# A fifth ring slot for weights, token-major x moved into the two rooms of transposed x, vg weights cut by rows

### What does this kernel compute?

```python
def layer(x, p, pre_g, w_in, sink, ln_g, ln_b, ws, bs, w_out, post_g, w_pe, w_pg):
    h = rms_norm(x, pre_g)
    z = h @ w_in                                   # 2048 x 5632
    q, k, v, g_attn, u, vg, g_gmlp = jnp.split(z, IN_SPLITS, axis=-1)
    q = rope(q.reshape(B, S, N_HEADS, HEAD_DIM))
    k = rope(k.reshape(B, S, N_KV, HEAD_DIM))
    a = window_attention(q, k, v, sink) * jax.nn.silu(g_attn)      # window 128, 8 heads, 2 kv heads
    m = spatial_gating(gelu(u), gelu(vg), ln_g, ln_b, ws, bs) * jax.nn.silu(g_gmlp)
    y = jnp.concatenate([a, m], axis=-1) @ w_out   # 2048 x 2048
    x = x + rms_norm(y, post_g)
    x = x + jax.nn.sigmoid(x @ w_pg) * (p @ w_pe)  # w_pg is 2048 x 2048
```

### What was edited?

The ring has five slots, and so the load of piece n + 4 is issued at the step of piece n. `xtm` is gone. The four token-major blocks of a tile now go through the two rooms of `xs`, in one sequence with the transposed pieces: the four blocks of tile t + 1, then the four pieces of h of tile t + 1, then the four of the residual of tile t. Their loads are issued at steps f = 0, 1, 5, 9 of pg instead of 0, 4, 8, 12; in the first tile at i = 3, 4, 9, 12 of the middle instead of 3, 8, 11, 14, and there the first two pieces of h are loaded at i = 20, 21 instead of 2, 3. Two neighbours in a ring of five are not always side by side, so vg's weights are cut into pieces of 1024 rows by 512 columns: a matmul reads 512 columns of one slot, the first eight of a group from one piece and the last eight from the next, each waited for where it is first read.

```diff
@@ -22,7 +22,7 @@
 UNITS = [(n, g) for g in range(2) for n in range(4)]
 NP = 38
 P_V, P_K, P_Q, P_GA, P_GG, P_VG, P_U, P_WO, P_PG = 0, 1, 2, 6, 10, 14, 18, 22, 30
-SLOTS = 4
+SLOTS = 5
 KEEP = 3
 
 
@@ -111,8 +111,8 @@
                 yield ("qk", t + 1, f // 2)
             if t + 1 < NT and f % 2 == 1 and f >= 3:
                 yield ("pv", t + 1, (f - 3) // 2)
-            if t + 2 < NT and f % 4 == 0:
-                yield ("xtm", t + 2, f // 4)
+            if t + 2 < NT and f in (0, 1, 5, 9):
+                yield ("xsl", "xst", t + 2, (f + 3) // 4)
             if t + 2 < NT and f % 4 == 3:
                 yield ("xst", t + 2, f // 4)
             if f in (5, 9, 13):
@@ -149,17 +149,16 @@
                 yield ("out", t - 1, 3)
             if nxt and i == 2:
                 yield ("tab", t + 1)
-                yield ("xsl", "h", t + 1, 0)
-            if nxt and i == 3:
-                yield ("xsl", "h", t + 1, 1)
-            if t == 0 and i == 3:
-                yield ("xtm", t + 1, 0)
+            if nxt and i in ((20, 21) if t == 0 else (2, 3)):
+                yield ("xsl", "h", t + 1, (i - 20) if t == 0 else (i - 2))
+            if t == 0 and i in (3, 4):
+                yield ("xsl", "xst", t + 1, i - 3)
             if not nxt and i in (2, 3):
                 yield ("xsl", "xres", t, i - 2)
             if t == 0 and i in (7, 10, 13, 16):
                 yield ("xst", t + 1, (i - 7) // 3)
-            if t == 0 and i in (8, 11, 14):
-                yield ("xtm", t + 1, (i - 5) // 3)
+            if t == 0 and i in (9, 12):
+                yield ("xsl", "xst", t + 1, (i - 3) // 3)
             if nxt and i == (17 if t == 0 else 2):
                 yield ("xr", t + 1)
             if nxt and i == (18 if t == 0 else 4):
@@ -325,7 +324,6 @@
         wr = sb("wr", [128, SLOTS, 4096], BF16)
         wpe = sb("wpe", [128, 2, 2048], BF16)
         pT = sb("pT", [128, 2, 512], BF16)
-        xtm = sb("xtm", [128, 2048], F32)
         xs = sb("xs", [128, 2, 2048], F32)
         tab = sb("tab", [128, 1280], F32)
         Bias = sb("Bias", [128, 8, 128], F32)
@@ -362,9 +360,9 @@
         def wslot(n):
             return wr[:, n % SLOTS, :].rearrange("p (k c) -> p k c", k=16)
 
-        def wpair(n):
-            s = n % SLOTS
-            return wr[:, s:s + 2, :].rearrange("p s (k c) -> p k s c", k=16)
+
+        def whalf(n):
+            return wr[:, n % SLOTS, :].rearrange("p (k c) -> p k c", k=8)
 
         def ready(n):
             return (("wcast%d" if first_pass(n) else "wload%d") % (n % SLOTS), n)
@@ -372,8 +370,10 @@
         XS = {}
         XS[("h0",)] = 0
         for t in range(NT):
-            for c in range(4):
-                if t + 1 < NT:
+            if t + 1 < NT:
+                for c in range(4):
+                    XS[("xst", t + 1, c)] = len(XS)
+                for c in range(4):
                     XS[("h", t + 1, c)] = len(XS)
             for c in range(4):
                 XS[("xres", t, c)] = len(XS)
@@ -403,7 +403,7 @@
                             k, f = take("x0f")
                             pe.wait_ge(*at("sq0", 16))
                             for i in range(16):
-                                ins = pe.matmul(psum[k][:, 0:128], lhsT=onesf[:, :], rhs=xtm[:, i * 128:(i + 1) * 128], start=(i == 0),
+                                ins = pe.matmul(psum[k][:, 0:128], lhsT=onesf[:, :], rhs=xs[:, 1, i * 128:(i + 1) * 128], start=(i == 0),
                                                 stop=(i == 15))
                             ins.then_inc(*sig("mm", "x0", 16))
                     elif kind == "bias":
@@ -488,11 +488,11 @@
                         k, f = take(*step)
                         for e in f:
                             pe.wait_ge(*e)
-                        pe.wait_ge(*at(*ready(n)))
-                        pe.wait_ge(*at(*ready(n + 1)))
                         for kc in range(16):
-                            ins = pe.matmul(psum[k][:, :].rearrange("p (s c) -> p s c", s=2), lhsT=hT[:, kc, b * 128:(b + 1) * 128],
-                                            rhs=wpair(n)[:, kc, :, :], start=(kc == 0), stop=(kc == 15))
+                            if kc % 8 == 0:
+                                pe.wait_ge(*at(*ready(n + kc // 8)))
+                            ins = pe.matmul(psum[k][:, :], lhsT=hT[:, kc, b * 128:(b + 1) * 128], rhs=whalf(n + kc // 8)[:, kc % 8, :],
+                                            start=(kc == 0), stop=(kc == 15))
                         ins.then_inc(*sig("mm", *step))
                     elif kind == "qk":
                         t, u = step[1:]
@@ -619,7 +619,7 @@
                                 act.activation(out=sq[:, i % 2, :], in_=ys[:, i, :], func=AF.Square).then_inc(*sig("sq0", i))
                         else:
                             act.wait_ge(*at("xs0", 0))
-                            act.activation(out=xtm[:, :], in_=xs[:, 0, :], func=AF.Square).then_inc(*sig("sq0", 16))
+                            act.activation(out=xs[:, 1, :], in_=xs[:, 0, :], func=AF.Square).then_inc(*sig("sq0", 16))
                     elif kind == "r0":
                         act.wait_ge(*at("eps"))
                         if step[1] == 1:
@@ -637,10 +637,11 @@
                         act.activation(out=esink[:, :], in_=esink[:, :], func=AF.Exp).then_inc(*sig("esink"))
                     elif kind == "xst":
                         t, j = step[1:]
-                        act.wait_ge(*at("xtm", t, j))
+                        n = XS[step]
+                        act.wait_ge(*at("xs%d" % (n % 2), n))
                         if t > 1:
                             act.wait_ge(*at("rcol", t - 1))
-                        act.activation(out=xtm[:, :], in_=xtm[:, :], func=AF.Square, accum_out=col(C_SSQ + j)).then_inc(*sig("xst", t, j))
+                        act.activation(out=xs[:, n % 2, :], in_=xs[:, n % 2, :], func=AF.Square, accum_out=col(C_SSQ + j)).then_inc(*sig("xst", t, j))
                     elif kind == "v":
                         t, pair = step[1:]
                         k = of(*step)
@@ -1088,18 +1089,14 @@
                         n = XS[step[1:]]
                         if n >= 2:
                             sp.wait_ge(*at(*xs_done(n - 2)))
-                        src = (xwin if step[1] == "h" else xres)[step[2], :, 4 * step[3]:4 * step[3] + 4, :]
-                        sp.dma_start(out=xs[:, n % 2, :], in_=src.rearrange("p k t -> p (k t)")).then_inc(*dma("xs%d" % (n % 2), n))
-                    elif kind == "xtm":
-                        t, j = step[1:]
-                        if j > 0:
-                            sp.wait_ge(*at("xst", t, j - 1))
-                        elif t > 1:
-                            sp.wait_ge(*at("xst", t - 1, 3))
+                        if n == 1:
+                            sp.wait_ge(*at("mm", "x0", 16))
+                        if step[1] == "xst":
+                            b = min(4 * step[2] + 1 + step[3], NBLK - 1)
+                            src = xtok[b * 128:(b + 1) * 128, :]
                         else:
-                            sp.wait_ge(*at("mm", "x0", 16))
-                        b = min(4 * t + 1 + j, NBLK - 1)
-                        sp.dma_start(out=xtm[:, :], in_=xtok[b * 128:(b + 1) * 128, :]).then_inc(*dma("xtm", t, j))
+                            src = (xwin if step[1] == "h" else xres)[step[2], :, 4 * step[3]:4 * step[3] + 4, :].rearrange("p k t -> p (k t)")
+                        sp.dma_start(out=xs[:, n % 2, :], in_=src).then_inc(*dma("xs%d" % (n % 2), n))
                     elif kind == "rst":
                         t = step[1]
                         sp.wait_ge(*at("rcol", t))
@@ -1183,6 +1180,12 @@
     return w.reshape(k, 128, n, 256).transpose(2, 1, 0, 3).reshape(n, 128, k * 256)
 
 
+def _halves(w):
+
+    n = w.shape[1] // 512
+    return w.reshape(2, 8, 128, n, 512).transpose(3, 0, 2, 1, 4).reshape(2 * n, 128, 4096)
+
+
 def kernel(x_prompt, x_sample, p_prompt, p_sample, pre_norm_g, w_in, attn_sink, gmlp_ln_g, gmlp_ln_b,
            gmlp_ws, gmlp_bs, w_out, post_norm_g, w_pe, w_pg):
     f = lambda a: np.ascontiguousarray(np.asarray(a, dtype=np.float32))
@@ -1190,7 +1193,7 @@
     cols = [wi[:, 1280:1536], wi[:, 1024:1280], wi[:, 0:1024], wi[:, 1536:2560], wi[:, 4608:5632], wi[:, 3584:4608], wi[:, 2560:3584]]
     by_col = lambda g: f(g).reshape(-1, 128).T
     wm = {
-        "w_all": np.ascontiguousarray(np.concatenate([_pieces(c) for c in cols] + [_pieces(f(w_out[0])), _pieces(f(w_pg[0]))])),
+        "w_all": np.ascontiguousarray(np.concatenate([_halves(c) if i == 5 else _pieces(c) for i, c in enumerate(cols)] + [_pieces(f(w_out[0])), _pieces(f(w_pg[0]))])),
         "w_pe": np.ascontiguousarray(f(w_pe[0]).reshape(2, 128, D).transpose(1, 0, 2).reshape(128, 2 * D)),
         "ws_t": np.ascontiguousarray(f(gmlp_ws[0]).transpose(2, 0, 1).reshape(128, 1024)),
```

### Where does the old version spend its time?

The page is one execution under the profiler, slowest core; times in us unless marked ns, Lnnn a source line. Parts: engine busy times, 40 slices in busy tenths (PEclk is TensorE's granted clock), DMA queues, the critical chain, the costliest instruction groups (busy, mean ns, idle before and its releaser), DMA issues.

```text
span 4793.5 us, 68978 instructions; the slowest of 8 cores (4753.3 to 4793.5 us)
## 1 busy us (share of the span) xinstructions
PE 4610.9 (96%) x22010; PEld 2141.4 (45%) x22010; DVE 1951.1 (41%) x1887; ACT 1595.1 (33%) x2558; POOL 2028.6 (42%) x1731
## 2 busy tenths in 40 slices
PE   7888699899999999999999999999999999999997
PEld 3334244344444444444444444444444444444443
DVE  2434244324443443444434443443444344343532
ACT  2423224133332423324233332423333242332322
POOL 2535336245363443535244263534436344353522
PEclk9999899999999999999999999999999999999999
DMA  8999989968566565756656566565755656565543
GB/s 180 197 185 214 187 209 246 222 223 237 202 185 229 193 197 208 212 195 211 212 193 205 206 197 212 199 198 202 221 201 187 228 191 197 202 216 195 178 172 131
DMA packets 145208, 967.64 MB, mean 202 GB/s; under 512 B 23392, under 2 KB 23392, under 8 KB 29664
## 3 DMA queue, kind: packets, MB, share of 16 engines
q1 hardware_dynamic: 131184, 876.99, 53.3%
q0 software_dynamic: 13392, 84.15, 12.6%
q10 hardware_dynamic: 288, 2.10, 0.1%
HBM read 940.34 MB, written 106.99 MB: 218 GB/s over the span
## 4 chain that ended last, share of the span: by engine, by line
PE 85%; DMA 11%; DVE 1%; issue 1%; POOL 1%; ACT 0%; SPq 0%; DVEq 0%; POOLq 0%; ACTq 0%
PE ps L482 33%; PE ps L592 17%; PE ps L551 15%; PE ps L494 8%; DMA w_s<-sb_wr 4%; DMA sb_wr<-w_s 3%; PE ps L465 2%; PE ps L601 2%; PE ps L453 2%; DMA sb_wr<-w_all 2%; PE ps L507 2%; PE ps L519 1%; DMA sb_ys<-xwin 1%; PE ps L526 1%; DMA sb_rB<-r_s 1%
## 5 line engine op out<-in xcount | busy, mean ns | idle before, releaser
L482 PE MATMUL ps<-sb_hT,sb_wr 128*128 128x512 bf16 x8192 | 1807.3, 381 | 55.9 <-DMA sb_wr<-w_s 49.5
L482 PEld LDWEIGHTS ps<-sb_hT,sb_wr 128*128 128x128 bf16 x8192 | 798.7, 98 | 1008.8 <-issue 79.3
L551 PE MATMUL ps<-sb_am,sb_wr 128*128 128x512 bf16 x4096 | 897.7, 381 | 23.4 <-DMA sb_wr<-w_all 20.8
L592 PE MATMUL ps<-sb_am,sb_wr 128*128 128x512 bf16 x4032 | 911.3, 379 | 0.0
L551 PEld LDWEIGHTS ps<-sb_am,sb_wr 128*128 128x128 bf16 x4096 | 400.0, 98 | 514.1 <-issue 45.3
L592 PEld LDWEIGHTS ps<-sb_am,sb_wr 128*128 128x128 bf16 x4032 | 394.4, 98 | 475.7
L1068 POOL TENSOR_TENSOR sb_acc<-sb_acc,sb_sq 128x512 f32<-128x512 f32 x240 | 322.1, 1342 | 534.2 <-ACT sb_sq L754 532.4
L494 PE MATMUL ps<-sb_wr,sb_hT 128*128 128x512 bf16 x2048 | 455.8, 383 | 31.4 <-DMA sb_wr<-w_all 31.4
L869 DVE SCALAR_TENSOR_TENSOR sb_th<-sb_th,ps 128x512 f32<-128x512 f32 x256 | 175.9, 687 | 756.9 <-ACT sb_th L702 756.9
L1005 POOL TENSOR_TENSOR sb_sA<-sb_sA,sb_tab 128x512 f32<-128x512 f32 x160 | 202.5, 1265 | 590.9 <-ACT sb_sA L667 590.1
L1073 POOL TENSOR_TENSOR sb_ys<-sb_ys,sb_spA 128x512 f32<-128x512 f32 x256 | 324.0, 1266 | 294.0 <-DVE sb_spA L862 152.8
(11 more groups left out here) (112 smaller groups left out, 4042.2 us busy)
## 6 DMA issues: line engine op xcount, KB each, us to landing
sb_wr<-w_s SPq DMA_DIRECT2D x533, 1024.0 KB, 5.9
sb_wr<-w_all POOLq DMA_DIRECT2D x75, 1024.0 KB, 15.2
sb_xs<-xres SPq DMA_DIRECT2D x64, 1024.0 KB, 6.9
yout<-sb_ys SPq DMA_DIRECT2D x64, 1024.0 KB, 6.8
sb_xs<-xwin SPq DMA_DIRECT2D x60, 1024.0 KB, 13.0
sb_xtm<-xtok SPq DMA_DIRECT2D x60, 1024.0 KB, 6.8
w_s<-sb_wr SPq DMA_DIRECT2D x38, 1024.0 KB, 15.5
sb_tab<-tab SPq DMA_DIRECT2D x16, 640.0 KB, 11.0
```

Source lines behind the costliest of these rows:

```text
L482: ins = pe.matmul(psum[k][:, :], lhsT=wslot(n)[:, kc, c0:c0 + 128], rhs=hT[:, kc, 0:512], start=(kc == 0), stop=(kc == 15))
L551: ins = pe.matmul(psum[k][:, :], lhsT=wslot(n)[:, kc, c0:c0 + 128], rhs=am[:, kc, :], start=(i == 0), stop=(i == 15))
L592: ins = pe.matmul(psum[k][:, :], lhsT=wslot(n)[:, kc, c0:c0 + 128], rhs=am[:, kc, :], start=(kc == 0), stop=(kc == 15))
```

### How fast was the old version?

| | us |
|---|---|
| median of 3 runs | 4806.73 |
| lowest, highest | 4802.53, 5104.02 |
| profiled execution | 4795.23 |
| its span on the slowest core (core 1) | 4793.5 |
| its span on the fastest core (core 7) | 4753.3 |
| TensorE busy | 4610.9 (96%) |
| GpSimd busy | 2028.6 (42%) |
| VectorE busy | 1951.1 (41%) |
| ScalarE busy | 1595.1 (33%) |
| read from and written to HBM | 940.34 MB, 106.99 MB |

### What did the forecast say?

TensorE was taken to bound the kernel, with gains only in the first tiles, where DMA engines are 97% busy. From 4807 us, 34 us of waits for weights and 3 of clock come off: 4770 us, range 4735 to 4800.

### What happened to the run time?

The edit hardly moved the run time (-0.49%).

| | before | changed |
|---|---|---|
| median of all runs, us | 4813.59 | 4783.19 |
| lowest, us | 4791.26 | 4772.86 |
| span of the slowest core in the profiled execution, us | 4793.5 | 4772.6 |
| mean span of the eight cores, us | 4774.5 | 4759.4 |
| TensorE busy, slowest core, us | 4610.9 | 4611.1 |

The ratio of the times is 0.9951, with a 95% interval of 0.9936 to 0.9965: about 24 us less. Some executions are disturbed (up to 5694.62 us before and 5437.12 us changed); they pull the medians and are left out of the ratio.

What follows compares the result with a forecast made beforehand.

Steps and rivals of the forecast that it cites:

- Nothing to win in the later tiles: From 1500 to 2100 us TensorE is busy for 599.46 of 600 us, so a fifth slot gains nothing there.
- A third of the 101.7 us of waits for weights: First tiles: TensorE's three main rows of waits for weights, 22 waits, sum to 101.7 us; 34 us of it should go.
- 6.6 us of cover for each wait: First tiles: one more piece in the ring, 32 matmuls at 0.207 us, covers 6.6 us of each wait for weights.
- waits of 14.8 and 16.0 us: First tiles: these long single waits for weights would lose less than half, while short ones could vanish.
- A few us of clock: 480 to 600 us, clock 0.86: 359 matmuls lose 8.6 us, of which perhaps 3 us come back.
- SyncE's stand on squares should mostly go, and pay: SyncE's queue stood 246.5 us for squares of token-major x; two rooms should mostly remove it, and cover pays fully there.
- The way to the other side: First tiles: h's first pieces, asked for late, are delayed by weight prefetch; two or three 15 us stalls give 4840 us.

### Why the prediction held, and where it missed

The prediction was 4770 us, 37 less than before; measured are 24 us less (ratio 0.9951, 0.9936 to 0.9965), with a median of 4783 us, inside its range of 4735 to 4800. The forecast was 37 us = 34 of waits for weights + 3 of clock. The 34 came, and about 12 of them were given back at another wait that the sum put at nothing; the 3 of clock were not seen.

**The main cause.** The fifth slot lets one more piece of weights be on its way, and TensorE's idle time for weights in the first tiles falls from 90.9 to 64.6 us a core (103.3 to 69.0 on the four slower cores, which set the time). With the ring put back to four slots and the rest of the change kept, the kernel took 1.0 of the time before (0.9974 to 1.0026) and waited 84.4 us for weights. Of what was won about 12 us came back at once as a wait for the two PSUM banks of the `Bias` product (6.5 to 18.2 us a core). All waits together fell by 11.6 us a core and the mean span by 15.1; on the four slower cores they fell by 19.0 and the span by 19.8, and this is the part that the time of the slowest core, 24 us less, goes with.

**Nothing to win in the later tiles: right.** From 1500 to 2100 us TensorE is busy for 599.46 of 600 us in both kernels. After 960 us the waits for weights are 4.1 us a core before and 2.5 changed.

**A third of the 101.7 us of waits for weights: right in size, not in the single waits.** The third was a judgement between 6.6 us of cover for each wait and DMA engines that are 97% busy, and that it came so close is in part luck. Measured: 34.3 of 103.3 us on the four slower cores, 33%, and 26.3 of 90.9 us over all eight, 29%. But waits of 14.8 and 16.0 us were to lose less than half. The one of 14.8 us was vg's, and vg's waits (31.4 us on core 1, 21.5 a core) vanished on all cores. It was not the extra piece alone: with four slots, and vg's weights cut by rows, they were already down to 11.6 us a core, while the waits of w_out's matmuls rose from 22.2 to 28.6. What is left came up at the matmuls of the other weights: the transfers of the first 960 us went from 91.5% to 95.3% of the engines, and the bytes had not changed.

**What the sum left out: the give-back at `Bias`.** The prediction took every wait for weights that goes for time that goes. At 127 us it was not so. VectorE made `Bias` only after the load of `w_pe` (weights that TensorE first reads at 426 us), which GpSimd issues after the rope of q and which landed at 155 us, 4 us later than before (24.2 us in flight against 18.5). TensorE came to that point earlier by the weights it no longer waited for, and stood there. At 160 us the changed kernel was 4 us behind the old one, with no wait for weights so far. With VectorE's wait for `w_pe` moved behind `Bias` in the changed kernel this wait was 0.0 us and the ratio 0.9905 (0.9881 to 0.9928). The same move in the kernel of four slots took away 6.5 us of that wait and added 8.5 us of waits for weights. It could be read ahead of the run. In the kernel before, core 1, the wait stood in the list of waits, and `w_pe` on the chain that ended last (start us, us):

```profile
PE ps L507 <- DVE sb_Bias L783: 6.4, 2, 5.9
...
132.84 18.50 DMA sb_wpe<-w_pe
```

**A few us of clock: not seen.** TensorE's busy time on the slowest core is 4610.9 us before and 4611.1 changed; the mean of the eight cores is 4.2 us less, but single cores moved by up to 13 us either way, so 3 us can neither be shown nor ruled out. From 480 to 600 us the granted clock rose from 0.86 to 0.92, but from 120 to 240 us, where the long wait for `Bias` now stands, it was 0.87 against 0.91. That stage in the kernel before, core 1 (us, busy and instructions of PE, PEld, DVE, ACT, POOL, then clock, DMA share, GB/s):

```profile
120.00:240.00 120.00, 99.02 (x436) 43.00 (x435) 57.57 (x61) 54.14 (x84) 63.67 (x63) 0.91 0.99 197
```

Over the eight cores it is the same: 0.88 to 0.92 in the one stage, 0.91 to 0.88 in the other. The clock went with where TensorE stood idle.

**SyncE's stand on squares should mostly go, and pay: wrong twice.** SyncE's stand on the squares of token-major x fell from 243.5 to 173.3 us only. And it was not worth anything: with four slots and two rooms it was 193.6 us and the time was that of before. The stands on weights to store and on the ends of stores paid no more. With the stores taken from a resident tile they fell from 385 to 92 us together, and TensorE waited 80.3 us for weights, more than the 64.6 of the changed kernel. (SyncE stood 49 us for the resident tile itself in that run, so it is no clean test.)

**The way to the other side did not come: late loads of h that stall TensorE.** In neither kernel does TensorE wait for h after the first tile, on any core. The last piece of the second tile's h did land 9 us later, at 321.6 us instead of 312.2, and VectorE was done with it at 328.5 us; TensorE first read it at 343.5. The 4840 us named for this way are two stalls on top of the 4807 us of before; on top of the forecast they would give about 4800.

**What sets the waits that are left.** Mostly the traffic of the first tiles, above all the loads with a cast. With half of each of these left out in tiles 1 and 2 the waits for weights fell to 32.4 us and the mean span by 42 us. With 22 MB of other transfers left out the span fell by 21 us. At 6.5 and 3.3 us of engine time for each MB these are 126 and 73 us, and both runs gave back about a third of it. Both runs cut the work of the DMA engines and the traffic of HBM together, so they do not tell which of the two is the limit. The Trainium skill, "DMA: Bandwidth & Descriptors", section "SWDGE vs HWDGE vs iDMA", says that a cast during a DMA has to be issued from GpSimd. In this kernel all 75 of these loads are in GpSimd's queue; no run here tried another. How much of the 32 us of waits that are left with half of each cast load is due to SyncE's one queue, in which weight loads stand behind the scales and h of the next tile, stays open; no run parted that.

### What carries over to other kernels?

When a change removes a wait, look for the next thing that TensorE needs at that point and what it hangs on; a small wait of now at a fixed arrival (here 6.4 us for a load that only a much later step needs) can take a good part of what is won. Judge a change by the cores that set the time: here the mean of all eight showed 11.6 us of waits less, the four slower ones 19.0. A deeper ring pays as far as the DMA engines have idle time to put the transfers in: read their busy share of the stage, by queue, and price a transfer in engine time, where here a load with a cast from float32 cost about twice as much for each MB landed as one without. The time for which an in-order queue stands says little, until a run without the stand shows that someone misses what is behind it.

### What did the runs show of the hardware that was not expected?

- A load with a cast took 6.5 us of all 16 DMA engines for each MB landed, others 3.3 us (changed kernel, first 960 us). That fits the bytes read, which are twice those landed, but no run parts the cast from the queue that it goes by. By this a 1.05 MB piece takes 6.8 us (an estimate), and 32 matmuls, the work of one piece, took 7.07 us at 130.56 us: loads with a cast alone would nearly fill the DMA engines at TensorE's pace.
- The price is not constant. From 235 to 290 us the changed kernel's two queues had 95.6% of the engines' time and moved only 139 GB/s, against 213 over the first 960 us; a load with a cast cost 0.730 x 55 / 4.22 = 9.5 us for each MB there. So a share near 100% does not tell how many bytes go through. Core 3, 235 to 290 us:

```profile
DMA packets 1693, 7.66 MB, mean 139 GB/s; under 512 B 664, under 2 KB 664, under 8 KB 792
...
q0 software_dynamic: 587, 4.22, 73.0%
q1 hardware_dynamic: 1104, 3.41, 22.6%
```

- A store of 2 KB of scales took 37 us from issue to its end at 240 us in the changed kernel and 15 us in the one before, with the DMA engines 99% and 95% busy from 240 to 360 us. Its bytes do not set that time; what makes the difference between 15 and 37 us is not shown.
